# Weights laid out partition first in memory, expert weights begun in steps along the tail, and the first steps of the own stage in another order

**Profile.** The page is one execution under the profiler, slowest core; times in us unless marked ns, Lnnn a source line. Parts: engine busy times, 40 slices in busy tenths (PEclk is TensorE's granted clock), DMA queues, the critical chain, the costliest instruction groups (busy, mean ns, idle before and its releaser), DMA issues.

```text
span 1829.8 us, 40970 instructions; the slowest of 8 cores (1815.4 to 1829.8 us)
## 1 busy us (share of the span) xinstructions
PE 1412.4 (77%) x16216; PEld 822.4 (45%) x16216; DVE 1068.1 (58%) x1306; ACT 1059.1 (58%) x1544; POOL 595.0 (33%) x1423
## 2 busy tenths in 40 slices
PE   2458898999599866777777888898537764699984
PEld 1247787888455412233333444444224443355431
DVE  4254444433365458998999998887315545442344
ACT  3226455555477578999998999998413221133322
POOL 2423333321256534321222122235551000433154
PEclk9779999999799957889888999999768876799997
DMA  8943452222334100000000000000199992679465
GB/s 132 152 102 91 93 131 84 65 66 72 108 119 118 60 27 18 10 10 7 4 10 10 2 10 10 10 10 8 30 188 242 239 242 85 138 94 109 93 202 189
DMA packets 127561, 155.21 MB, mean 85 GB/s; under 512 B 46288, under 2 KB 89552, under 8 KB 127376
## 3 DMA queue, kind: packets, MB, share of 16 engines
q0 software_dynamic: 54080, 69.21, 22.3%
q1 hardware_dynamic: 73296, 83.38, 15.3%
HBM read 146.51 MB, written 35.91 MB: 100 GB/s over the span
## 4 chain that ended last, share of the span: by engine, by line
PE 46%; DVE 15%; ACT 11%; issue 9%; POOL 7%; DMA 6%; POOLq 1%; SPq 0%; ACTq 0%; DVEq 0%
DVE s_junk L1352 8%; PE bank L1851 7%; PE bank L1086 6%; PE bank L1205 5%; PE bank L783 5%; ACT s_Eb L1280 5%; PE bank L1569 4%; PE bank L747 4%; PE bank L1209 3%; DMA s_x1g<-x_d,s_idx 3%; ACT s_Ab L1276 2%; PE bank L811 2%; DMA s_sgab<-sga_d 2%; PE bank L711 2%; PE bank L470 1%
## 5 line engine op out<-in xcount | busy, mean ns | idle before, releaser
L1352 DVE TENSOR_SCALAR_CACHE_REDUCE s_junk<-s_sc,s_point 128x1280 uint8<-128x1280 f32 (+11 forms) x198 | 500.4, 2577 | 57.1 <-POOL s_point L1427 47.1
L1280 ACT ACTIVATE s_Eb<-bank 128x1024 bf16<-128x1024 f32 x272 | 278.3, 1029 | 54.7 <-PE bank L1209 37.5
L1276 ACT ACTIVATE s_Ab<-bank 128x1024 bf16<-128x1024 f32 (+1 forms) x288 | 276.8, 994 | 7.4 <-PE bank L1197 6.9
L1205 PE MATMUL bank<-s_Mb,s_ident 128*128 128x512 bf16 x544 | 180.4, 416 | 47.0 <-ACT s_Eb L1280 30.1
L1425 POOL TENSOR_SCALAR s_flag<-s_cnt,s_Q2tab 128x1 f32<-128x1 f32 x198 | 63.3, 320 | 327.3 <-DVE s_junk L1352 325.8
L1197 PE MATMUL bank<-s_kiT,s_qiTb 64*128 64x512 bf16 (+1 forms) x576 | 123.3, 427 | 57.5 <-ACT s_Ab L1276 35.9
L1569 PE MATMUL bank<-s_wo,s_mT 128*128 128x512 bf16 x256 | 87.4, 517 | 51.9 <-DVE s_mT L1648 51.9
L1209 PEld LDWEIGHTS bank<-s_qTb,s_KT 64*128 64x128 bf16 x2176 | 65.7, 98 | 132.3 <-issue 132.3
L1086 PE MATMUL bank<-s_wA,s_hTA 128*128 128x512 bf16 (+1 forms) x768 | 125.1, 320 | 0.0
L783 PE MATMUL bank<-s_hTB,s_wB 128*128 128x128 bf16 x2048 | 121.0, 220 | 1.1 <-issue 1.1
L1236 PE MATMUL bank<-s_V,s_Eb 128*128 128x66 bf16 x2176 | 119.2, 198 | 1.9 <-ACT s_Osb L1295 1.4
(11 more groups left out here) (267 smaller groups left out, 2632.2 us busy)
## 6 DMA issues: line engine op xcount, KB each, us to landing
s_xt<-x_full SPq DMA_DIRECT2D x42, 512.0 KB, 3.7
s_gsh<-s_gT SPq DMA_DIRECT2D x256, 39.0 KB, 2.0
s_xob<-x_full SPq DMA_DIRECT2D x16, 512.0 KB, 10.0
x_d<-s_x1r SPq DMA_DIRECT2D x16, 512.0 KB, 11.3
s_W<-w_down POOLq DMA_DIRECT2D x16, 512.0 KB, 39.2
s_wB<-w_own POOLq DMA_DIRECT2D x2, 2048.0 KB, 45.9
sga_d<-s_sga_s SPq DMA_DIRECT2D x16, 256.0 KB, 2.4
mc_d<-s_mc_s SPq DMA_DIRECT2D x16, 256.0 KB, 2.3
```

What stands on the lines that cost most here:

```text
L1205: e.matmul(d[:, h, :].rearrange("p (a b) -> p a b", a=4), ident[:], Mb[:, kb, :].unsqueeze(1).to_broadcast([128, 4, 128]), start=True, sto ...
L1276: e.activation(Ab[n % 6][:, :, 0:W], pair(r)[:, :, 0:W], AF.Relu).then_inc(a_ring, 1)
L1280: e.activation(Eb[n % 3][:], pair(r), AF.Exp, scale=ATT_SCALE).then_inc(a_ring, 1)
L1352: e.tensor_scalar(junk[p][:, 0:L], sc[t % 3][:, 0:L], pt[p][:], 0.0, ALU.is_ge, ALU.add, accum_out=cnt[p][:]).then_inc(v_cnt[p], 1)
```

**Starting point.**

- time, median of 3 runs: 1831.97 us (1831.77 to 1836.83)
- profiled execution, its own time: 1831.09 us
- span of the profiled core (slowest of 8): 1829.8 us
- spans of the 8 cores: 1815.4 to 1829.8 us
- PE busy: 1412.4 us (77%)
- VectorE, ScalarE, GpSimd busy: 1068.1, 1059.1, 595.0 us
- chain that ended last: PE 46%, DVE 15%, ACT 11%, issue 9%, POOL 7%, DMA 6%
- DMA, software queue (GpSimd's): 54080 packets, 69.21 MB, 22.3% of 16 engines' span
- DMA, hardware queue (SyncE's): 73296 packets, 83.38 MB, 15.3%

**Reference program.**

```python
h = rms_norm(x, g_mix); z = h @ w_in
u_conv, q, k, v, qi, ki, wi, gc, ga = split(z)          # 8 heads of 64, 8 index heads of 64
q, k, qi, ki = rope(...)
y_conv = conformer_conv(u_conv, ...)                    # GLU, depthwise conv of 31, layer norm, silu, @ w_out
y_attn = dsa_attention(q, k, v, qi, ki, wi) @ w_attn_out # relu index scores, top 256 keys, softmax
x = x + (sigmoid(gc) * y_conv + sigmoid(ga) * y_attn) @ w_o
h2 = rms_norm(x, g_ffn)
x = x + hier_moe(h2, ...)   # 4 groups top 1, then 4 experts top 2; silu(h2 @ w_gate) * (h2 @ w_up) @ w_down
return rms_norm(x, g_final)
```

**Change tried.** All weight inputs are laid out by partition, so that each partition's share of a matrix is one contiguous run: 32 KB or 33 KB for the own stage's q and u weights, 64 KB for the gates, 16 and 32 KB for the output projections, 8 KB for each piece of an expert (gate and up interleaved into one input). The one SBUF buffer wB becomes three. The output projections are loaded by 2 DMAs in place of 12, an expert's gate and up by 2 in place of 4. In the tail GpSimd first waits until the gates and x of blocks 0 and 1 have landed, then issues the 24 pieces of the first two experts, two for each block whose mT is done. In the own stage the first GLU comes ahead of the last turn of q, the first shift ahead of its store; the convolution taps are made before the first rope; the cosine is taken from the reduced angle of the sine with four instructions in place of eleven; and the angles of the second half of the tables are made near the end of the own stage instead of before its loop. The arithmetic is otherwise the same.

```diff
-    w_own = din("w_own", [D, WOWN])
-    w_key = din("w_key", [D, 1088])
+    w_q_d = din("w_q", [128, 8 * 1032])
+    w_u_d = din("w_u", [128, 8 * 1024])
+    w_gates_d = din("w_gates", [128, 8 * 2048])
+    w_key_d = din("w_key", [128, 8 * 1088])
...
-    wg_d = din("w_gate", [16, D, 256])
-    wu_d = din("w_up", [16, D, 256])
-    wd_d = din("w_down", [16, 256, D])
+    wr_d = din("w_r", [128, 8 * 20])
+    wco_d = din("w_conv_out", [128, 4 * D])
+    wao_d = din("w_attn_out", [128, 4 * D])
+    wo_d = din("w_o", [128, 8 * D])
+    wgu_d = din("w_gate_up", [4, 2, 128, 4 * 2048])
+    wd_d = din("w_down", [4, 128, 4 * 2048])
...
-        wB = sb("wB", [128, 8, WOWN], BF16)
+        wQ = sb("wQ", [128, 8, 1032], BF16)
+        wU = sb("wU", [128, 8, 1024], BF16)
+        wG = sb("wG", [128, 8, 2048], BF16)
...
-            for q, shift in enumerate((0.0, float(0.5 * np.pi))):
-                at_least(e, a_sin, 2 * k + q)
-                v.hold()
-                if q:
-                    step(e.tensor_scalar(ang[:], ang[:], shift, None, ALU.add))
-                step(e.tensor_scalar(kf[:], ang[:], 1.0 / two_pi, None, ALU.mult))
-                step(e.tensor_copy(ki[:], kf[:]))
-                step(e.tensor_copy(kf[:], ki[:]))
-                step(e.scalar_tensor_tensor(tmp[:], kf[:], -C1, ang[:], ALU.mult, ALU.add))
-                step(e.scalar_tensor_tensor(tmp[:], kf[:], -C2, tmp[:], ALU.mult, ALU.add))
-                step(e.tensor_scalar(kf[:], tmp[:], float(np.pi), -two_pi, ALU.is_gt, ALU.mult))
-                step(e.tensor_tensor(tmp[:], tmp[:], kf[:], ALU.add))
-                step(e.tensor_scalar(kf[:], tmp[:], -float(np.pi), two_pi, ALU.is_lt, ALU.mult))
-                step(e.tensor_tensor(tmp[:], tmp[:], kf[:], ALU.add))
-                e.tensor_scalar(tmp[:], tmp[:], -3.1415925, 3.1415925, ALU.max, ALU.min).then_inc(v_ang, 1)
+            at_least(e, a_sin, 2 * k)
+            v.hold()
+            step(e.tensor_scalar(kf[:], ang[:], 1.0 / two_pi, None, ALU.mult))
+            step(e.tensor_copy(ki[:], kf[:]))
+            step(e.tensor_copy(kf[:], ki[:]))
+            step(e.scalar_tensor_tensor(tmp[:], kf[:], -C1, ang[:], ALU.mult, ALU.add))
+            step(e.scalar_tensor_tensor(tmp[:], kf[:], -C2, tmp[:], ALU.mult, ALU.add))
+            step(e.tensor_scalar(kf[:], tmp[:], float(np.pi), -two_pi, ALU.is_gt, ALU.mult))
+            step(e.tensor_tensor(tmp[:], tmp[:], kf[:], ALU.add))
+            step(e.tensor_scalar(kf[:], tmp[:], -float(np.pi), two_pi, ALU.is_lt, ALU.mult))
+            step(e.tensor_tensor(tmp[:], tmp[:], kf[:], ALU.add))
+            e.tensor_scalar(tmp[:], tmp[:], -3.1415925, 3.1415925, ALU.max, ALU.min).then_inc(v_ang, 1)
+            e.wait_ge(v_ang, 2 * k + 1)
+
+            step(e.tensor_scalar(ang[:], tmp[:], float(0.5 * np.pi), None, ALU.add))
+            step(e.tensor_scalar(kf[:], ang[:], float(np.pi), -two_pi, ALU.is_gt, ALU.mult))
+            step(e.tensor_tensor(ang[:], ang[:], kf[:], ALU.add))
+            e.tensor_scalar(ang[:], ang[:], -3.1415925, 3.1415925, ALU.max, ALU.min).then_inc(v_ang, 1)
+            e.wait_ge(v_ang, 2 * k + 2)
+            dve_angles.n = v.n
+
+        dve_angles.n = 0
+
+        def act_angles(e, k):
+            for q, (dst, src) in enumerate(((sinT, ra["tmp"]), (cosT, ra["ang"]))):
                 e.wait_ge(v_ang, 2 * k + q + 1)
-            dve_angles.n = v.n
-
-        dve_angles.n = 0
-
-        def act_angles(e, k):
-            for q, dst in enumerate((sinT, cosT)):
-                e.wait_ge(v_ang, 2 * k + q + 1)
-                e.activation(dst[:, k::2, :], ra["tmp"][:], AF.Sin).then_inc(a_sin, 1)
+                e.activation(dst[:, k::2, :], src[:], AF.Sin).then_inc(a_sin, 1)
...
-            for k0, k1 in ((0, 2), (2, 8)):
-                e.dma_start(out=wB[:, k0:k1, 0:WU], in_=w_own_v[:, k0:k1, 0:WU]).then_inc(d_wq, 16)
+            e.dma_start(out=wQ[:].rearrange("p k c -> p (k c)"), in_=w_q_d).then_inc(d_wq, 16)
             load_unit(e, 3, UROWS[3])
             for p in range(2):
                 e.memset(gT[p][:, :, 160:164], 0.0)
@@ -614,15 +617,13 @@
             load_unit(e, 4, UROWS[4])
             scales(1)
             load_unit(e, 5, UROWS[5])
-            for k0 in (0, 4):
-                e.dma_start(out=wB[:, k0:k0 + 4, WU:WGC], in_=w_own_v[:, k0:k0 + 4, WU:WGC]).then_inc(d_wu_, 16)
+            e.dma_start(out=wU[:].rearrange("p k c -> p (k c)"), in_=w_u_d).then_inc(d_wu_, 16)
             scales(2)
             load_unit(e, 6, UROWS[6])
             scales(3)
             load_unit(e, 7, UROWS[7])
-            for k0 in (0, 4):
-                e.dma_start(out=wB[:, k0:k0 + 4, WGC:], in_=w_own_v[:, k0:k0 + 4, WGC:]).then_inc(d_wgate, 16)
-            e.dma_start(out=wco[:], in_=wco_d.rearrange("(k p) c -> p k c", p=128)).then_inc(d_wco, 16)
+            e.dma_start(out=wG[:].rearrange("p k c -> p (k c)"), in_=w_gates_d).then_inc(d_wgate, 16)
+            e.dma_start(out=wco[:].rearrange("p k c -> p (k c)"), in_=wco_d).then_inc(d_wco, 16)
...
-            for s in range(K):
+            for s in range(K - 1):
                 q_store(s)
                 if s + 3 > K:
                     for u in US[s + 3]:
                         load_unit(e, u, UROWS[u])
             e.wait_ge(p_mem, 1)
             shift(0)
+            q_store(K - 1)
+            for u in US[K + 2]:
+                load_unit(e, u, UROWS[u])
...
-                    e.wait_ge(a_qst, 2 * K)
+                    e.wait_ge(d_wu_, 16)
+                    e.wait_ge(a_qst, 2 * (K - 1))
...
+            glu(0)
             turn_q(K - 1)
-            glu(0)
             glu(1)
...
+            sig(0)
             keep_q(K - 1)
-            sig(0)
             sig(1)
-            act_angles(e, 1)
             norm_in(K + 1)
...
+                if j == NS - K + 2:
+                    act_angles(e, 1)
...
             dve_angles(e, 0)
+            e.wait_ge(d_cv, 16 * 5)
+            e.tensor_tensor(cw[:].rearrange("p c m q -> p (c m) q"), i32o[:].unsqueeze(1).to_broadcast([128, 128, 32]),
+                            wdw[:].unsqueeze(2).to_broadcast([128, 128, 32]), ALU.mult).then_inc(v_cw, 1)
             e.wait_ge(a_sin, 2)
             for s in range(K):
                 keeps(s + 1)
                 rope(s)
-            e.wait_ge(d_cv, 16 * 5)
-            e.tensor_tensor(cw[:].rearrange("p c m q -> p (c m) q"), i32o[:].unsqueeze(1).to_broadcast([128, 128, 32]),
-                            wdw[:].unsqueeze(2).to_broadcast([128, 128, 32]), ALU.mult).then_inc(v_cw, 1)
             glu(0)
             glu(1)
-            dve_angles(e, 1)
-            e.wait_ge(a_sin, 4)
...
+                if j == NS - K + 1:
+                    e.wait_ge(p_qi, NS)
+                    dve_angles(e, 1)
...
-                    for kc in range(4):
-                        e.dma_start(out=wao[:, kc, :], in_=wao_d[kc * 128:(kc + 1) * 128, :]).then_inc(d_wao, 16)
-                    for kc in range(8):
-                        e.dma_start(out=wo[:, kc, :], in_=wo_d[kc * 128:(kc + 1) * 128, :]).then_inc(d_wao, 16)
+                    e.dma_start(out=wao[:].rearrange("p k c -> p (k c)"), in_=wao_d).then_inc(d_wao, 16)
+                    e.dma_start(out=wo[:].rearrange("p k c -> p (k c)"), in_=wo_d).then_inc(d_wao, 16)
...
-            for u in range(2):
-                pool_gu(e, u)
-            for u in range(2):
-                pool_dn(e, u)
-
-        def pool_gu(e, u):
-            p = u % 2
-            for g in range(4):
-                for half, t in ((0, Ua[p]), (1, Ub[p])):
-                    tv = t[:].rearrange("p (g k c) -> p g k c", g=4, k=4)
-                    for c0, src in ((0, wg_d), (256, wu_d)):
-                        e.dma_start(out=tv[:, g, :, c0:c0 + 256],
-                                    in_=src[4 * g + u].rearrange("(k p) c -> p k c", p=128)[:, 4 * half:4 * half + 4, :]
-                                    ).then_inc(d_gu[p], 16)
-
-        def pool_dn(e, u):
-            for g in range(4):
-                e.dma_start(out=W[u][:].rearrange("p (g k c) -> p g k c", g=4, k=2)[:, g],
-                            in_=wd_d[4 * g + u].rearrange("(k p) c -> p k c", p=128)).then_inc(d_dn, 16)
+
+            for p in range(2):
+                e.wait_ge(d_m[p], 32)
+                e.wait_ge(d_xo[p], 16)
+            for n in range(24):
+                at_least(e, v_mT, n // 2)
+                if n < 16:
+                    pool_gu(e, n // 8, n // 2 % 4, n % 2)
+                else:
+                    pool_dn(e, n // 4 - 4, n % 4)
+
+        def pool_gu(e, u, g, half):
+
+            t = (Ua, Ub)[half][u % 2]
+            e.dma_start(out=t[:, 2048 * g:2048 * g + 2048], in_=wgu_d[u, half][:, 2048 * g:2048 * g + 2048]
+                        ).then_inc(d_gu[u % 2], 16)
+
+        def pool_dn(e, u, g):
```

(77 more changed lines are left out.)

**Predicted.** It took waits for transfers in the own stage's first 125 us and the tail as all there was to win: 14 + 13 + 11 + 2 = 40 us, rounded down to 38, giving 1794 us, range 1772 to 1818.

**After the run.** Change in run time: +0.23%.

The change made no gain: the changed kernel takes 1835.08 us (median of 20 runs) against 1831.53 us for the kernel before, timed beside it. The ratio is 1.0023, with a 95% interval of 1.0012 to 1.0034. So it is slower by about 0.2%, which lies within the band of 0.3%.

A forecast was written before the change was run, and what follows sets the result against it.

The forecast's parts named there:

- The tail's backlog: Tail: saturated DMA engines cause the 23.33 us wait for gates; pacing removes it, a net gain of 11 us.
- crowded slots: Tail: the same bytes paced over twelve blocks give back about 12 us of the removed gates wait.
- the strongest way to be slower: Long software-queue runs crowd out gates and x; twelve blocks wait 4 us longer, 48 in all, about 1842 us; slower 0.05.
- The stage boundary: Waits of 11.61 us for GpSimd's queue and 9.67 us for first gates give back 8 and 5: 13 us.
- The further 2 us for the gather of rows behind the tail: The 15.35 us gather behind later weights loses perhaps 2 us, as they still stand ahead of it.
- The opening: First 125 us of the own stage: shorter PE waits for weights, roped q and shifted input gain 14 us.
- Nearly all of the 8.6 us ahead of the first convolution: Own stage: earlier first GLU and shift take nearly all of PE's 8.6 us wait for shifted input.
- the two at 6 us: Own stage: larger runs and fewer issues take some 6 us off waits for first weights (18.1) and roped q (22.3).
- The loop of the own stage: Own stage after its first 125 us: given no term, as gains were expected only in the opening and the tail.

**Why the prediction was wrong.**

It forecast a gain of 38 us (1794 us, 1772 to 1818) with a chance of 0.88 for faster. Measured were 1835.08 us against 1831.53 us, a ratio of 1.0023. In the following the tail is the stretch from its first memset to the write of the sorted index, the loop of the own stage that from the first to the last convolution matmul, and a block's gates are the 256 KB load `s_sgab<-sga_d` that SyncE issues.

**The main cause: long runs in GpSimd's queue, two 1 MB pieces to a block (as float32 in memory), made the small loads of the tail late.** A second loss of like size lies in the own stage, where the change moved fifteen VectorE instructions onto the path (last point below). The tail went from 213.8 to 226.9 us (medians of the cores). With the experts' weights alone put back into short runs, at the same two pieces per block, it took 210.5 us; with long runs and all pieces at once 243.6 us; with long runs and one piece per block 203.3 us. As a table, tail in us:

| | all at once | two per block | one per block |
|---|---|---|---|
| short runs (1 and 4 KB) | 213.8 | 210.5 | not tried |
| long runs (8 KB) | 243.6 | 226.9 | 203.3 |

At two pieces per block the layout costs 16.4 us. At all at once the difference is 29.8 us, but the 213.8 is the kernel before, in which the rest of the change is undone too. The mechanism can be read from the DMA views of core 7 between 1330 and 1560 us (packets, MB, share of 16 engines' span), before and then changed:

```profile
q0 software_dynamic: 20201, 14.65, 48.6%
q1 hardware_dynamic: 12096, 30.77, 40.6%
...
s_sgab<-sga_d SPq DMA_DIRECT2D x16, 256.0 KB, 10.7
```

```profile
q1 hardware_dynamic: 12096, 30.77, 41.1%
q0 software_dynamic: 3636, 12.76, 35.0%
...
s_sgab<-sga_d SPq DMA_DIRECT2D x16, 256.0 KB, 15.9
```

A packet of the software queue (GpSimd's) took 48.6% x 230 us x 16 / 20201 = 0.09 us of one engine before and 35.0% x 230 x 16 / 3636 = 0.35 us after; one of SyncE's queue took 0.12 us in both. While a load of gates is late, the two queues get nearly the same number of packets. These are the rows of core 7 in the one such wait before (1482 to 1505 us) and in the first one of the changed kernel (1364 to 1386 us):

```profile
q0 software_dynamic: 1135, 2.15, 59.4%
q1 hardware_dynamic: 1236, 3.14, 44.6%
```

```profile
q0 software_dynamic: 707, 2.57, 74.1%
q1 hardware_dynamic: 748, 1.95, 29.4%
```

With long runs and all pieces at once it was 3100 against 3263 packets from 1345 to 1440 us. So each packet of SyncE's queue has about one packet of the other beside it, and what SyncE's loads get of the engines goes by how long that other packet is: 29.4% beside packets of 0.37 us, 44.6% beside packets of 0.19 us. Beside the packets of the gate and up weights before (0.07 us each between 1400 and 1450 us) SyncE's queue took 54.7%, did not always have work waiting (3557 against 6438 packets), and no load was late. In the changed kernel the loads land later: the gates' median goes from 10.7 to 15.9 us, close to the 17.5 us that two blocks leave them, and three in the chain go past it (23.25, 24.40 and 27.64 us from issue to landing, 23 us lost, against one before with 5.8 us lost). The Trainium skill, DMA: Bandwidth & Descriptors, section Queues, rings and completion order, says that each DMA engine goes round the queue rows that have work, one packet at a time; by that rule a queue with larger packets gets the larger share, and the near-equal counts and unequal shares of the traces here agree.

The steps of the prediction, one by one:

- *The tail's backlog makes one 23 us wait; the steps remove it, crowded slots lose 12 us again: a gain of 11 us.* This is the step that failed, in its cause and in its price. It asked how many bytes there are and when they are begun, and not who yields when both queues want an engine. Before, the DMA engines were no less full from 1357 to 1480 us (share 1.12, against 1.04 in the wait itself), with no late load in the chain, while the short packets of gate and up went through; the one late load came when the down weights followed, with packets of 0.19 us. That the longer packets made it late fits, but was not tried alone. The steps do not remove it: with the weights in short runs and the steps kept, a load of 21 to 26 us stood in the chain of every core, and the tail was only 3.3 us shorter than before (210.5 against 213.8 us), no more than the some 4 us that the first gates gained. The price was wrong too: a load that lands after 23.33 us costs 5.8 us, as two blocks take 20.5 us in any case, so 11 us were not there to be won. With long runs the same wait came three times. The prediction named this very mechanism as the strongest way to be slower, with 48 us; it is real with 13 us on the whole tail, and was given too small a chance.
- *The stage boundary gives 13 us.* It gave 3 us at the queue (11.61 to 8.63 us on core 7) and 5 us at the first gates (9.67 to 4.97 us); core 7 had the longest queue wait before, and in the medians of the eight cores it is 1.5 us (10.4 to 8.9) and 4.2 us (9.7 to 5.5), about 6 us in all. The queue's wait ends 18 to 21 us after the last issue, with 2 DMAs as with 12: the changed kernel issues at 1308.38 us and gets through at 1329.06, the kernel before ended its issues at 1322.58 us and got through at 1340.65. That looks like a wait for the 6 MB (as float32) themselves and not for the issuing, though it was not tried alone. The 5 us at the first gates lie inside the tail's 13.1 us, so the rest of the tail lost 18 us. The further 2 us for the gather of rows behind the tail did not come: 15.35 us before, 15.22 us changed.

```profile
1307.73 0.66 POOL L1464 DMA_DIRECT2D s_wao<-w_attn_out  x1 [0.82 <-DVE s_msk L1366]
1308.38 0.56 POOL L1465 DMA_DIRECT2D s_wo<-w_o  x1
```

- *The opening gives 14 us.* It gave 18.5 us, for a reason that was half right. Nearly all of the 8.6 us ahead of the first convolution was to go, and 8.1 us stayed. The queue of SyncE shows why (changed kernel, core 7):

```profile
92.83 11.68 SPq L666 DMA_DIRECT2D s_gsh<-s_gT  x16
```

  The shifted copy is 16 DMAs, 0.73 us of issue each; the last is issued at about 104.5 us and the convolution starts at 106.0. Four traces with the new order show 10.8 to 11.7 us for it. Brought forward together with the GLU, it only keeps its distance. The gain came from the waits for weights (18.1 to 6.5 us) and roped q (22.3 to 0.5 us), less a new wait of 17.9 us for ScalarE's write of `s_qiT_s`, where the prediction had valued the two at 6 us: in the first 105 us the software queue moved the same bytes in 68.4% instead of 89.3% of the time (packets, MB, share; before, then changed), and with the own stage's weights read from rows again the first convolution came at 111.9 us, 8 us later than the 103.9 us of a variant with the new opening on the same chip. The rest of the 18.5 us goes to the reordered steps by subtraction; they were not undone by themselves.

```profile
q0 software_dynamic: 4970, 13.65, 89.3%
```

```profile
q0 software_dynamic: 1872, 13.68, 68.4%
```

- *The loop of the own stage is left out of the sum.* That put the loop at nothing, without a reason. It lost 13.0 us, and 11 of them come back (332.0 us against 343.1) when the second half of the angles is made ahead of the loop again. The diff moved fifteen VectorE instructions, 8.5 us, from a place where PE stood waiting for the shifted copy to a place between one block's norm and the next one's statistics, which PE waits for. The prediction does not name the angles, neither as a gain where they leave nor as a cost where they arrive. The long wait of PE for the sums of the statistics is the trace of it (PE's waits from the first convolution to the end of the stage, core 7; us in total, times, longest; before, then changed): 9.7 us at its longest, where before it was 2.0, and 10 us more in total:

```profile
PE bank L792 <- POOL s_sumc L600: 10.3, 7, 2.0
```

```profile
PE bank L796 <- POOL s_sumc L604: 20.7, 7, 9.7
```

With the experts' weights in short runs and the angles ahead of the loop, the kernel took 1811.10 us, 0.988 of before (0.984 to 0.992), a gain of about 22 us; the opening's 18.5 us and the boundary's 6 us come to 24. So the two losses explain why nothing was gained, and of the 38 us forecast some 16 were not in the change even without them, the tail's 11 above all.

**What to carry to other kernels.**

When a bulk transfer shares the DMA engines with small loads that a block waits for, its layout sets the share of each, and making the bulk faster can make the kernel slower. Size the bulk by the time of a block: here one 1 MB piece of long runs per block of 10.24 us left no late load on any core, two left three. A load's time in the chain is not its price: count only what goes beyond the time that it had anyway. And when a diff moves work away from one place, price it at the place where it arrives.

**What the runs showed of the hardware that was not expected.**

Longer runs are cheaper in DMA time but not by as much as the packets fall: in the tail the software queue moved 14.65 MB in 48.6% of 230 us before (131 GB/s, counted at the bf16 side) and 12.76 MB in 35.0% after (158 GB/s), with less than a fifth of the packets.

In several variants of the changed kernel, the unedited one among them, cores in neighbouring twos (2 and 3, 4 and 5, 6 and 7) had a granted clock near 0.87 in the loop of the own stage where the others had 0.96, and took 357 to 361 instead of about 342 us for the same matmuls. The kernel before, timed on the same chips, showed it in one of 33 comparable runs, and the changed kernel in none of its 18 comparable runs of the result, where it was timed beside the kernel before. All variants with it reach their first convolution at 101 to 114 us instead of 124 us, but so does the changed kernel in the trace of one of those 18 runs (106 us); whether the denser opening, the chip or both bring it was not tried. The slowest core sets the time, so a gain of 15 us on every core can vanish behind it, and here it blurred the totals of most variants: the stretches of single cores were the better evidence.
